# A transformer step on eight cores: an early token loop, the order of first loads, small score tiles and two norms rearranged

## The chip, the cores and the metric

One Trainium2 chip, one program on its 8 cores. No core talks to another; each has its own eighth of the prompt's queries and of the sample's. The metric is the device time of the slowest core, in microseconds.

## What is computed

One layer of a streaming encoder, for 1024 prompt frames and 32 sample frames, width 1024, in fp32:

```python
def rms_norm(x, g): return x * rsqrt(mean(x * x) + EPS) * g
qa, ka, va, qb, kb, vb, ga, gb = split(rms_norm(x, g0) @ w_in)   # 8 heads a, 2 kv heads, 8 heads b
oa = sliding window attention (64 frame chunks, 128 back, sinks, relative bias)
# branch b, stick-breaking:
z = qb @ kb.T * SCALE                       # kb, vb: cached rows ahead of the sample's own
log_w = z + reverse_cumsum(where(vis, log_sigmoid(-z), 0))
ob = where(vis, exp(log_w), 0) @ vb
mix = (sigmoid(ga) * (oa @ w_br_a) + sigmoid(gb) * (ob @ w_br_b)) @ w_out
x = x + rms_norm(mix, g1)
x = x + rms_norm((silu(h @ w_gate) * (h @ w_up)) @ w_down, g3),  h = rms_norm(x, g2)
```

Keys and values of the prompt and of the sample are outputs too.

## The kernel before

Everything lies transposed: 128 channels on the partitions, tokens along the columns. The list of tokens has 1056 columns (the core's own block and the one before it first, then the 32 sample frames, then the rest), the core's own queries are 132 columns (`OWN`: 128 prompt, 4 sample). A weight tile is 128 x 1024, 512 KB. Since a fp32 product is slow, most operands are split: ScalarE rounds a tile to its high half (`split_hi`, L567), VectorE makes the low half (`split_lo`, L1317), and TensorE does three products of halves. Loads go through one queue, SP, which stands still at each wait; `load_w(i)` (L482) waits until the tile that had the same place in SBUF is split. There are 17 raw places and 8 of split tiles.

**Front** (to 45 us). `ARRIVAL` gives the order in which the pieces of the first two key tiles (`k00` is pair 0, piece 0, which holds the tiles 0 and 1 of the contraction) and the eight blocks x0 to x7 of the token list are asked for, and in the same order ScalarE and VectorE take them: `x_first` (L579) rounds a block to x_hi, `square` squares the block before it, `x_rest` (L1333) makes x_lo and `add_squares` (L1343) adds the squares up. TensorE does `early_keys(k)` (L890, L895) for both pairs and block k, and ahead of block 7 it sums the added squares over the channels with a matrix of ones, in four column groups of 32 (L915). From that sum come the token scales, `rstd_bc`. Then the small products ka and va (L943).

**Token loop and V product** (to 71 us). `x_norm(k)` (L1387) scales block k in place, `x_first_half` and `x_rest_half(k)` (L635, L1392) split it. In the loop over k VectorE also makes `split_lo(2)` and, at k = 5, the scales of the own tokens and the scaled ka and va (`kva_scaled`); behind it `k_scale`, six instructions, scales the keys. TensorE meanwhile does half of the V product for all tiles of tokens, contraction block by block (L964, L951), then turns va (L972).

**Slots** (77 to 198 us). `ITEMS` are 14 attention items: four of branch A, `As` (sample), four of branch B, `Bs` (sample, slot 9), four more of B. In slot n TensorE does the scores of item n, then units of projections (`BESIDE`), turns the weights of item n-1 (`turn`, L1156, L1152) and weighs the values with them. VectorE and ScalarE run the same slots by lists of their own: `stick(n)` (the scans, L1506, and the product, L1512), evictions, and `SPLITS[n]` weight tiles. The first slots also split the early keys (`k_first`, `k_rest`). The rows of z of the sample item of B are 8 heads x 4 queries = 32 rows, from `qz_b`, which is zero outside a head's own part (L1108 to L1111).

**Behind the slots.** The branch product, `m32`, the output product in fp32 (L1259); per output tile VectorE scales own tokens (`xog`, L1603), splits two weight tiles, scales the mix (L1609) and adds the squares (L1589), which TensorE sums (`added_sum`, L1247 and L1249). `keep_busy` (L880) fills the time until the root and its reciprocal are there. Then x1g in four pieces of two tiles (L1626, L1628), rounded by ScalarE (L831) and taken by the first gate and up tiles (L1274). x1 itself follows (L1634, L1636), its squares are summed at L1240, and the gate and up products run in pairs with VectorE until 291 us, then the down product.

Of the kernel before, what the change touches and what calls it, by code (L numbers as in the profile page):

```python
# [8 lines left out]
ALU = mybir.AluOpType  # L9
# [50 lines left out]
K_PIECES = [(0, 2), (2, 4), (4, 8)]  # L60
W_PLACES = 8
# [5 lines left out]
ARRIVAL = ["k00", "x0", "k10", "x1", "k01", "k11", "x2", "x3", "k02", "k12", "x4", "x5", "x6", "x7"]  # L67
# [98 lines left out]
def build(nc, x_list, x_own, w_stream, gains, consts, sinks, rel_bias, onehot, cache_ka, cache_va, cache_kb,  # L166
# [3 lines left out]
    with ExitStack() as outer:  # L170
# [25 lines left out]
        RAW_AT, W_AT = 154752, 171136  # L196
# [23 lines left out]
        wgt_s = tiny("wgt_s", [SROWS, BKEYS])  # L220
        fail_s = tiny("fail_s", [SROWS, BKEYS + 1])
# [28 lines left out]
        xog = at("xog", [P, KT, OWN], V_AT + 26880)  # L250
# [10 lines left out]
        v_parts = at("v_parts", [P, 2 * P], HEADS_AT + 28704)  # L261
# [17 lines left out]
        va = at("va", [P, 4, P], SUMS_AT + 3 * piece)  # L279
        ka_hi = at("ka_hi", [P, 2 * P], SUMS_AT + 3 * piece + 2048, F32R)  # L280
        ka_lo = at("ka_lo", [P, 2 * P], SUMS_AT + 3 * piece + 3072, F32R)
# [181 lines left out]
        def _(sp):  # L463
# [80 lines left out]
            sp.wait_ge(pv_done, FIRST_B)  # L544
            sp.dma_start(cvb[:, :, :], cache_vb).then_inc(cache_b_loaded, 16)
# [12 lines left out]
        def _(act):  # L558
# [102 lines left out]
            def v_evict(n):  # L661
# [8 lines left out]
                if t == 2:  # L670
                    need(act, folded, half)
                    act.activation(v_parts[:, :], src, ACT.Copy, scale=DROP).then_inc(v_out, 1)
                    return
# [50 lines left out]
            def item(n):  # L724
# [13 lines left out]
                elif kind == "Bs":  # L738
                    act.wait_ge(z_done, through(n))
                    act.wait_ge(edges, 1)  # L740
                    z = z_bank[0:SROWS, 1, 0:BKEYS]
# [9 lines left out]
            def turned_out(n):  # L751

                kind = ITEMS[n][0]
                if kind in ("As", "Bs"):
                    b = kind == "Bs"
                    act.wait_ge(turned, through(n))
                    act.activation(wt_s[0:DEC, 2 * b, :], turn_bank[0:DEC, 0, 0:SROWS], ACT.Copy)
                    m = 2 if b else 1
                    act.activation(wt_s[:, 2 * b + 1:2 * b + 1 + m, :],
                                   turn_bank[:, 0, SROWS:(1 + m) * SROWS].rearrange("p (m s) -> p m s", m=m), ACT.Copy).then_inc(wt_out, 1)  # L760
# [16 lines left out]
            for n in range(N_ITEMS + 2):  # L777
# [12 lines left out]
                if n < 2:  # L790
                    for c in range(3):
                        k_first(n, c)
# [35 lines left out]
            for n in range(4):  # L828
# [1020 lines left out]
```

## Time and profile before

| | us |
|---|---|
| median of 3 runs | 346.15 |
| shortest and longest run | 328.21, 347.79 |
| the profiled execution | 328.09 |
| span of its slowest core, core 2 | 326.1 |
| spans of the eight cores | 322.4 to 326.1 |
| TensorE matmuls busy (core 2) | 308.7 |
| VectorE, ScalarE busy | 261.2, 214.1 |

The span runs from the first to the last instruction of a core. Times in the views are microseconds from the start of the span of the core named. In a timeline a line is one or several equal instructions in a row; the bracket at its end is the idle time of that engine ahead of it and what ended it. A fp32 matmul shows as two.

### The profile page before, as it was taken

How to read it: one execution, taken by the hardware profiler on the slowest of the kernel's cores; microseconds unless marked ns; L12 is line 12 of the kernel's file. 1: busy time of each engine (PE TensorE's matmuls, PEld its weight loads, DVE VectorE, ACT ScalarE, POOL GpSimd, SP SyncE). 2: the span in 40 equal slices, each digit the busy share in tenths (PEclk: the TensorE clock that was granted, in tenths of full speed). 3: DMA queues.
4: the chain of work that ended last, by engine and by line, in shares of the span. 5: the costliest groups of instructions: out<-in, count | busy, mean ns of one | idle time of the engine just before them, and what ended most of it. 6: DMA issues, size and time to landing. Idle time of an engine off the chain costs nothing.

```text
span 326.1 us, 8769 instructions; the slowest of 8 cores (322.4 to 326.1 us)
## 1 busy us (share of the span) xinstructions
PE 308.7 (95%) x3753; PEld 280.4 (86%) x3753; DVE 261.2 (80%) x371; ACT 214.1 (66%) x348; POOL 8.9 (3%) x17
## 2 busy tenths in 40 slices
PE   8998999989999999999999999999999999999991
PEld 8897887768986786888789799989999999999991
DVE  1499899878645725699876796898699999989954
ACT  3699654378555444879566778632798888789911
POOL 0000000001011110200000000000000000000000
PEclk9999999999999999999999999999999999999996
DMA  6994438885710225693999649789999999999201
GB/s 161 306 327 168 131 85 162 76 255 201 245 52 22 64 66 177 225 258 125 311 304 333 261 130 293 285 255 297 307 324 308 336 339 329 338 292 332 110 4 66
DMA packets 22014, 70.61 MB, mean 217 GB/s; under 512 B 2776, under 2 KB 5400, under 8 KB 21976
## 3 DMA queue, kind: packets, MB, share of 16 engines
q1 hardware_dynamic: 21976, 70.05, 69.9%
q8 instruction: 30, 0.49, 0.6%
q14 instruction: 8, 0.07, 0.0%
HBM read 68.26 MB, written 1.79 MB: 215 GB/s over the span
## 4 chain that ended last, share of the span: by engine, by line
PE 51%; DVE 26%; ACT 10%; DMA 6%; issue 6%; SPq 1%; ACTq 0%; DVEq 0%
DVE w L1317 14%; PE bank L985 10%; PE bank L964 7%; PE bank L1049 7%; PE bank L1040 7%; PE bank L988 5%; DMA w_raw<-in_w_stream 3%; DMA x_raw<-in_x_list 3%; DVE square_sum L1343 2%; PE bank L1135 2%; ACT w L567 2%; PE bank L1201 2%; PE bank L1022 2%; ACT wgt L748 1%; ACT wt L766 1%
## 5 line engine op out<-in xcount | busy, mean ns | idle before, releaser
L1317 DVE SCALAR_TENSOR_TENSOR w<-w_raw,w 128x1024 f16<-128x1024 f32 x100 | 118.7, 1216 | 8.8 <-ACT w L567 8.8
L567 ACT ACTIVATE w<-w_raw 128x1024 f16<-128x1024 f32 x100 | 101.6, 1052 | 2.4 <-DMA w_raw<-in_w_stream 2.0
L985 PE MATMUL bank<-xn,w 128*128 128x132 f16 x960 | 65.0, 220 | 0.0
L985 PEld LDWEIGHTS bank<-xn,w 128*128 128x128 f16 x960 | 57.5, 97 | 2.1 <-issue 1.6
L988 PE MATMUL bank<-xn,w 128*128 128x132 f16 x480 | 37.8, 220 | 0.0
L988 PEld LDWEIGHTS bank<-xn,w 128*128 128x128 f16 x480 | 30.2, 97 | 0.0
L964 PE MATMUL bank<-w,x 128*128 128x256 f16 x192 | 22.7, 273 | 2.1 <-issue 1.4
L985 PE MATMUL bank<-act,w 128*128 128x132 f16 x352 | 23.8, 220 | 0.0
L964 PEld LDWEIGHTS bank<-w,x 128*128 128x128 f16 x192 | 18.0, 98 | 5.4 <-issue 1.6
L1049 PE MATMUL bank<-x,w 128*128 128x384 f16 (+1 forms) x144 | 22.5, 313 | 0.0
L1506 DVE TENSOR_TENSOR_SCAN fail<-fail 128x512 f32<-128x512 f32 x16 | 19.2, 1239 | 4.1 <-ACT fail L749 4.0
L1040 PE MATMUL bank<-w,x 128*128 128x256 f16 x192 | 21.8, 273 | 0.0
L985 PEld LDWEIGHTS bank<-act,w 128*128 128x128 f16 x352 | 21.2, 97 | 0.0
L1040 PEld LDWEIGHTS bank<-w,x 128*128 128x128 f16 x192 | 18.5, 98 | 2.7 <-issue 0.2
L1049 PEld LDWEIGHTS bank<-x,w 128*128 128x128 f16 x144 | 14.0, 98 | 7.0 <-issue 0.2
L635 ACT ACTIVATE x<-x_raw,gain_lift 128x1056 f16<-128x1056 f32 x8 | 9.4, 1176 | 11.0 <-DVE x L1392 10.9
L1333 DVE SCALAR_TENSOR_TENSOR x_lo<-x_raw,gain,x_hi 128x1056 fp32r<-128x1056 f32 x8 | 10.5, 1315 | 7.1 <-ACT x_hi L579 7.1
L1259 PE MATMUL bank<-m,w_raw 128*128 128x132 f32 x128 | 14.6, 276 | 0.0
L1259 PEld LDWEIGHTS bank<-m,w_raw 128*128 128x128 f32 x128 | 14.5, 190 | 0.0
L1530 DVE SCALAR_TENSOR_TENSOR k_lo<-bank,k_hi 128x384 fp32r<-128x384 f32 (+1 forms) x6 | 3.1, 524 | 14.1 <-ACT k_hi L703 14.1
L812 ACT ACTIVATE sq<-bank 128x132 f32<-128x132 f32 x16 | 4.5, 281 | 15.0 <-PE bank L1259 7.7
L988 PE MATMUL bank<-act,w 128*128 128x132 f16 x176 | 13.9, 220 | 0.5 <-DVE w L1317 0.5
(225 smaller groups left out, 516.6 us busy)
## 6 DMA issues: line engine op xcount, KB each, us to landing
w_raw<-in_w_stream SPq DMA_DIRECT2D x114, 512.0 KB, 9.1
x_raw<-in_x_list SPq DMA_DIRECT2D x8, 528.0 KB, 10.8
bias<-rel_scratch SPq DMA_DIRECT2D x1, 1024.0 KB, 20.3
out_kb<-k_near SPq DMA_DIRECT2D x1, 576.0 KB, 3.0
own<-in_x_own SPq DMA_DIRECT2D x1, 528.0 KB, 6.4
w_raw<-in_w_stream SPq DMA_DIRECT2D x4, 128.0 KB, 7.6
w_raw<-in_w_stream SPq DMA_DIRECT2D x2, 256.0 KB, 10.8
ckb<-in_cache_kb SPq DMA_DIRECT2D x1, 512.0 KB, 5.1
```

The costliest lines, as they stand in the source:

```text
L567: act.activation(w16[:, w_place(i), 0, :, :], w_raw[raw_place(i)][:, :, :], ACT.Copy, scale=W_LIFT).then_inc(w_hi_done, 1)
L635: act.activation(x16[:, k, 0, :], x_lifted(k), ACT.Copy, scale=gain_lift[:, k:k + 1]).then_inc(x16_hi, 1)
L964: last = pe.matmul(v_bank(t)[0:r, :].rearrange("r (n d) -> r n d", n=2), x16[:, k, xm, OFF[t]:OFF[t] + r], w16[:, T_V:T_V + 2, wm, k, :], ...
L985: pe.matmul(acc_of(s), w16[:, place, 0, s, :], x[:, m, k_of(s), :], start=first_of(s) and m == 0, stop=False)
L988: last = pe.matmul(acc_of(s), w16[:, place, 1, s, :], x[:, 0, k_of(s), :], start=False, stop=last_of(s) and not wait_rest)
L1022: last = pe.matmul(to[:, 0:OWN], w_raw[place][:, k, :], h_own[:, k, :], start=(k == 0), stop=(k == KT - 1))
L1040: last = pe.matmul(to[0:r, 0:2 * P].rearrange("r (n d) -> r n d", n=2), x16[:, k, xm, OFF[n]:OFF[n] + r], w16[:, w_place(T_V_MORE):w_place ...
L1049: last = pe.matmul(to[:, 0:width], w16[:, w_place(i), wm, k, :], x16[:, k, xm, at_:at_ + width], start=(k == 0 and m == 0), stop=(k == KT ...
L1259: last = pe.matmul(acc(e), w_raw[place][:, k, :], m32[:, k, :], start=(k == 0), stop=(k == KT - 1))
L1317: dve.scalar_tensor_tensor(w16[:, w_place(i), 1, :, :], w_raw[raw_place(i)][:, :, :], W_LIFT, w16[:, w_place(i), 0, :, :], ALU.mult, ALU.s ...
L1333: dve.scalar_tensor_tensor(x_lo[:, k, :], x_raw[:, k, :], gain[:, 0, k:k + 1], x_hi[:, k, :].bitcast(F32), ALU.mult, ALU.subtract).then_in ...
L1506: done = dve.tensor_tensor_scan(f, f, f, fail[:, head, 513:514] if far else 1.0, ALU.mult, ALU.min)
```

## The change

- First loads: `x1` is asked for ahead of `k10`. TensorE does blocks 0 and 1 for pair 0, then for pair 1.
- Square sums: VectorE no longer adds the last block's squares; TensorE sums the added squares and the last squares in two calls each, into the same place.
- Token loop: nothing but `x_norm` and `x_rest_half` is left in it. Splits 2 and 3, the own scales and the scaled ka and va follow it. `k_scale` moves to slots 0 and 1, `k_first` and `k_rest` one slot later. Waits that stood for the scaled keys and the normed tokens go with it.
- The B sample item: scores of each pair go to a column group of their own (32 rows each of 128), the mask first; its turns take 128 rows and the copies behind pick the rows that count.
- `xog` is made in slots 12 and 13, four instructions each, instead of in the output loop; it gets another place in SBUF.
- x1g is made, rounded and taken in five pieces of 1, 1, 2, 2 and 2 tiles; ten filler calls instead of twelve.

The diff, cut to its core (places in SBUF, and the waits that only name the new pieces, are left out):

```diff
+X1_PIECES = [(0, 1), (1, 2), (2, 4), (4, 6), (6, 8)]
-ARRIVAL = ["k00", "x0", "k10", "x1", "k01", "k11", "x2", "x3", "k02", "k12", "x4", "x5", "x6", "x7"]
+ARRIVAL = ["k00", "x0", "x1", "k10", "k01", "k11", "x2", "x3", "k02", "k12", "x4", "x5", "x6", "x7"]
@@ sync
             load_w(9)
-            sp.wait_ge(k_scaled, 6)
-            sp.wait_ge(x_normed, KT)
-            sp.wait_ge(own_reversed, 1)
             sp.dma_start(va[:, 3, :], cache_va).then_inc(cache_a_loaded, 16)
             for i in range(10, 19):
                 load_w(i)
+            sp.wait_ge(k_scaled, 6)
             sp.wait_ge(more_hi, 4)
@@ scalar
-            act.wait_ge(k_scaled, 6)
             act.wait_ge(kva_scaled, 2)
-            act.wait_ge(own_reversed, 1)
-            act.wait_ge(x_normed, KT)
             act.activation(ka_hi[:, :], ka_near[:, 0:2 * P], ACT.Copy).then_inc(ka_hi_done, 1)
...
-                if n < 2:
+                if 1 <= n < 3:
                     for c in range(3):
-                        k_first(n, c)
+                        k_first(n - 1, c)
@@ tensor
+            def early_first(p, k):
+                j = next(j for j, (a, b) in enumerate(K_PIECES) if a <= k < b)
+                pe.wait_ge(xhi_done, k + 1)
+                pe.wait_ge(kw_lo, 2 * j + p + 1)
+                for m, w in enumerate((w_hi, w_lo)):
+                    for c, (at_, width) in enumerate(CHUNKS):
+                        pe.matmul(k_bank(p, c)[:, 0:width], w[:, p, k, :], x_hi[:, k, at_:at_ + width],
+                                  start=(k == 0 and m == 0), stop=False)
...
             keep_busy(bank[3][:, 0, :], 22)
-            for k in range(5):
+            for p in range(2):
+                for k in range(2):
+                    early_first(p, k)
+                    early_rest(p, k)
+            for k in range(2, 5):
                 early_keys(k)
...
-            pe.wait_ge(sq_summed, KT - 1)
-            for own_part in (True, False):
+            for own_part, first in ((True, True), (True, False), (False, True), (False, False)):
+                if own_part and first:
+                    pe.wait_ge(sq_summed, KT - 2)
+                elif own_part:
+                    pe.wait_ge(squared, KT)
                 for g in range(4):
-                    last = pe.matmul(..., ones[:, 0:DEC], square_sum[:, at_:at_ + width], start=True, stop=True)
+                    last = pe.matmul(..., ones[:, 0:DEC],
+                                     square_sum[:, at_:at_ + width] if first else squares[:, (KT - 1) % 2, at_:at_ + width],
+                                     start=(own_part and first), stop=not first, skip_group_check=True)
...
                 elif kind == "Bs":
+                    pe.matmul(z_bank[:, 1, 0:DEC], ident_r[:, :], hide[:, P:], start=True, stop=False, skip_group_check=True)
                     for p in range(PAIRS):
-                        pe.matmul(z_bank[0:SROWS, 1, 0:DEC], qz_b[:, p, :], k_near[:, p, 2 * P:NEAR], start=(p == 0), stop=False)
-                    pe.matmul(z_bank[0:SROWS, 1, 0:DEC], ident_r[:, 0:SROWS], hide[:, P:], start=False, stop=True)
+                        pe.matmul(z_bank[DEC * p:DEC * (p + 1), 1, DEC:BKEYS], qz_b[:, p, :], ckb[:, p, :], start=False, stop=True, skip_group_check=True)
                     for p in range(PAIRS):
-                        last = pe.matmul(z_bank[0:SROWS, 1, DEC:BKEYS], qz_b[:, p, :], ckb[:, p, :], start=(p == 0), stop=(p == PAIRS - 1))
+                        last = pe.matmul(z_bank[DEC * p:DEC * (p + 1), 1, 0:DEC], qz_b[:, p, :], k_near[:, p, 2 * P:NEAR], start=False, stop=True, skip_group_check=True)
...
-            keep_busy(turn_bank[:, 0, :], 12)
+            keep_busy(turn_bank[:, 0, :], 10)
-            for ks in range(4):
-                pe.wait_ge(h_16, ks + 1)
+            for i, (a, b) in enumerate(X1_PIECES):
+                pe.wait_ge(h_16, i + 1)
@@ vector
-            add_squares(KT - 1)
...
-                if k == 4:
-                    split_lo(2)
-                if k == 5:
-                    ... own_scale, ka_near and va_near
             x_rest_half(KT - 1)
-            for p in range(2):
-                for c in range(3):
-                    k_scale(p, c)
+            split_lo(2)
             split_lo(3)
+            ... own_scale, ka_near and va_near
...
-                if 1 <= n < 3:
+                if n < 2:
                     for c in range(3):
-                        k_rest(n - 1, c)
+                        k_scale(n, c)
+                if 2 <= n < 4:
+                    for c in range(3):
+                        k_rest(n - 2, c)
...
                 for _ in range(splits):
                     split_lo(w_next)
                     w_next = next_split(w_next)
+                if n in (12, 13):
+                    dve.wait_ge(pv_done, ITEMS.index(("Bs", 0)) + 1)
+                    for j in range(4 * (n - 12), 4 * (n - 12) + 4):
+                        dve.scalar_tensor_tensor(xog[:, j, :], own[:, j, :], gain[:, 2, j:j + 1], own_scale[:, :],
+                                                 ALU.mult, ALU.mult).then_inc(xog_ready, 1)
...
             for j in range(KT):
-                dve.scalar_tensor_tensor(xog[:, j, :], own[:, j, :], gain[:, 2, j:j + 1], own_scale[:, :],
-                                         ALU.mult, ALU.mult).then_inc(xog_ready, 1)
...
-            for n in range(4):
-                ks = slice(2 * n, 2 * n + 2)
-                dve.tensor_tensor(x1g[:, ks, :], mixgg[:, ks, :], over(0, 2), ALU.mult).then_inc(x1_step, 1)
+            for n, (a, b) in enumerate(X1_PIECES):
+                ks = slice(a, b)
+                dve.tensor_tensor(x1g[:, ks, :], mixgg[:, ks, :], over(0, b - a), ALU.mult).then_inc(x1_step, 1)
```

## Rows read from the trace of the kernel before

**Rows 1.** Busy us (instructions) by stage, core 2: PE, PEld, DVE, ACT, POOL, PEclk, DMA share, GB/s.

```profile
233.00:291.00 58.00, 57.80 (x1000) 57.62 (x997) 56.36 (x75) 47.99 (x64) 0.00 (x0) 1.00 1.00 325
...
319.00:326.10 7.10, 0.49 (x2) 0.30 (x2) 3.95 (x7) 0.50 (x2) 0.00 (x0) 0.65 0.21 76
sum 326.10, PE 308.70 PEld 280.42 DVE 261.16 ACT 214.11 POOL 8.89; mean PE 22.05 PEld 20.03 DVE 18.65 ACT 15.29 POOL 0.63
```

**Rows 2.** Timeline of PE, the front: start, us, line, operands, count, idle before it.

```profile
1.08 8.16 PE L880 MATMUL bank<-ones 128*128 128x132 f32 x44 [1.08 <-DVE epst L1321]
...
12.77 0.75 PE L890 MATMUL bank<-x_hi,w_hi 128*128 128x288 f32 x3 [0.65 <-ACT x_hi L579]
...
15.76 0.65 PE L890 MATMUL bank<-x_hi,w_hi 128*128 128x288 f32 x3
...
32.52 0.70 PE L915 MATMUL bank<-square_sum,ones 128*32 128x256 f32 x16 [1.45 <-DVE square_sum L1343]
33.15 0.76 PE L890 MATMUL bank<-x_hi,w_hi 128*128 128x288 f32 x3
```

**Rows 3.** Timeline of ACT, the first arrivals.

```profile
6.29 1.18 ACT L579 ACTIVATE x_hi<-x_raw,gain 128x1056 fp32r<-128x1056 f32 x1 [2.51 <-DMA x_raw<-in_x_list]
8.68 0.42 ACT L572 ACTIVATE w_hi<-w_raw 128x256 fp32r<-128x256 f32 x1 [1.22 <-DMA w_raw<-in_w_stream]
11.54 1.18 ACT L579 ACTIVATE x_hi<-x_raw,gain 128x1056 fp32r<-128x1056 f32 x1 [2.44 <-DMA x_raw<-in_x_list]
```

**Rows 4.** Timeline of PE, the V product.

```profile
46.53 2.79 PE L964 MATMUL bank<-w,x 128*128 128x256 f16 x24
...
49.48 2.79 PE L964 MATMUL bank<-w,x 128*128 128x256 f16 x24
...
68.97 1.91 PE L964 MATMUL bank<-w,x 128*128 128x256 f16 x16 [1.42 <-issue]
```

**Rows 5.** Timeline of PE of core 6, the same place.

```profile
67.81 1.91 PE L964 MATMUL bank<-w,x 128*128 128x256 f16 x16 [1.70 <-issue]
```

**Rows 6.** DMA: queue (packets, MB, share), then an issue by line (KB, us to landing).

```profile
q8 instruction: 30, 0.49, 0.6%
...
bias<-rel_scratch SPq DMA_DIRECT2D x1, 1024.0 KB, 20.3
```

**Rows 7.** Timeline of PE, the B sample scores and what follows.

```profile
156.92 0.44 PE L1108 MATMUL bank<-k_near,qz_b 128*32 128x32 f32 x8
...
159.27 1.09 PE L985 MATMUL bank<-xn,w 128*128 128x132 f16 x16
```

**Rows 8.** Timeline of DVE, then PE, slot 13 and the last turn.

```profile
189.66 2.46 DVE L1506 TENSOR_TENSOR_SCAN fail<-fail 128x512 f32<-128x512 f32 x2
192.15 1.22 DVE L1512 TENSOR_TENSOR wgt<-wgt,fail 128x1024 f32<-128x1024 f32 x1
...
193.76 1.04 PE L1156 MATMUL bank<-cst,wgt 128*128 128x128 f32 x8
```

**Rows 9.** Timeline of DVE, ACT and PE, output norm and first gate tiles.

```profile
219.38 0.35 DVE L1603 SCALAR_TENSOR_TENSOR xog<-own,gain,own_scale 128x132 f32<-128x132 f32 x1
222.49 0.43 DVE L1626 TENSOR_TENSOR x1g<-mixgg,inv 128x264 f32<-128x264 f32 x1
225.39 0.43 DVE L1628 TENSOR_TENSOR x1g<-x1g,xog 128x264 f32<-128x264 f32 x1
...
219.53 0.28 ACT L812 ACTIVATE sq<-bank 128x132 f32<-128x132 f32 x1 [1.26 <-PE bank L1259]
...
220.35 0.46 PE L1247 MATMUL bank<-sq,ones 128*128 128x132 f32 x2 [0.85 <-DVE sq L1589]
220.87 2.86 PE L880 MATMUL bank<-ones 128*128 128x132 f32 x24
223.99 3.87 PE L1274 MATMUL bank<-xn,w 128*128 128x132 f16 x64 [0.26 <-ACT xn L831]
230.96 2.02 PE L1240 MATMUL bank<-sq,ones 128*128 128x132 f32 x16
```

More of the change, by code:

```diff
@@ L670, in v_evict @@
                 if t == 2:
+                    act.wait_ge(x16_lo, KT)
                     need(act, folded, half)
@@ L1149, in turn @@
                     if kind in ("As", "Bs"):
-                        src = wgt_s if kind == "Bs" else pr_s
+                        src, rows = (wgt_s, P) if kind == "Bs" else (pr_s, SROWS)
                         for m, (at_, width) in enumerate(((0, DEC), (DEC, P), (DEC + P, P))[:3 if kind == "Bs" else 2]):
-                            last = pe.transpose(turn_bank[0:width, 0, m * SROWS:(m + 1) * SROWS], src[:, at_:at_ + width], ident[0:SROWS, 0:SROWS])
+                            last = pe.transpose(turn_bank[0:width, 0, m * rows:(m + 1) * rows], src[:, at_:at_ + width], ident[0:rows, 0:rows])
                     else:
@@ L1268, in _ @@
                 pe.wait_ge(w_lo_done, split_no(T_GU + 2 * f + n) + 1)
-            for ks in range(4):
-                pe.wait_ge(h_16, ks + 1)
+            for i, (a, b) in enumerate(X1_PIECES):
+                pe.wait_ge(h_16, i + 1)
                 for f, n in firsts:
-                    for k in range(2 * ks, 2 * ks + 2):
+                    for k in range(a, b):
                         for half in range(2):
@@ L1277, in _ @@
                 for k in range(KT):
-                    pe.wait_ge(h_split, k // 2 + 1)
+                    pe.wait_ge(h_split, next(i for i, (a, b) in enumerate(X1_PIECES) if a <= k < b) + 1)
                     last = pe.matmul(acc(E_GU + f, n), w16[:, w_place(T_GU + 2 * f + n), 0, k, :], xn[:, 1, k, :],
@@ L1623, in _ @@
             dve.wait_ge(xog_ready, KT)
[L1624 to L1626 removed]
+            for n, (a, b) in enumerate(X1_PIECES):
+                ks = slice(a, b)
+                dve.tensor_tensor(x1g[:, ks, :], mixgg[:, ks, :], over(0, b - a), ALU.mult).then_inc(x1_step, 1)
                 dve.wait_ge(x1_step, 2 * n + 1)
                 dve.tensor_tensor(x1g[:, ks, :], x1g[:, ks, :], xog[:, ks, :], ALU.add).then_inc(x1_step, 1)
[L1629 to L1630 removed]
+            for n, (a, b) in enumerate(X1_PIECES):
+                ks = slice(a, b)
                 dve.wait_ge(h_16, n + 1)
@@ L1757, in core_consts @@
     out[:, 2 * P + TILES] = NEG if c == 0 else 0.0
-    j, r = np.arange(DEC)[None, :], np.arange(SROWS)[:, None] % DQ
+    j, r = np.arange(DEC)[None, :], i[:, None] % DQ
     out[:, 2 * P + TILES + 1 + DEC:] = i[:, None] % DEC == np.arange(DEC)[None, :]
-    out[:SROWS, 2 * P + TILES + 1:2 * P + TILES + 1 + DEC] = np.where((j > r) & (j < DQ * (c + 1)), 0.0, HIDE)
+    out[:, 2 * P + TILES + 1:2 * P + TILES + 1 + DEC] = np.where((j > r) & (j < DQ * (c + 1)), 0.0, HIDE)
     return out
```

81 lines of the change are left out of this document (38 added, 43 removed).

## The prediction

> **What bounds the kernel now.** Read the busy times by stage first, and their sum [rows 1]: TensorE works 308.7 of 326.1 us, so only about 17 us of the span can be won without giving it less work. From 233 to 291 us TensorE and VectorE are both busy to within 2 us, so whatever moves the start of that stage moves the end. Then the view of who waited for whom, with TensorE's timeline beside it, gives the gaps that an edit can close. Three of them touch the change: TensorE waits 1.45 us for the last square sum [rows 2], 1.42 us in the V product for nothing that the profile shows [rows 4], and 0.85 us for the added squares at the output norm [rows 9]. In the slots it waits only shortly, for ScalarE's copies of turned weights. The token norm loop of VectorE is not among them: after the first matmul of the V product its only stop is the one of 1.42 us.
>
> The rows are of core 2, the slowest: span 326.1 us, execution 328.09 us, so 2.0 us lie around the span. That execution is 0.04% under the shortest of the three runs shown (328.21) and 5.2% under their median (346.15). The sum is made for an execution like the profiled one.
>
> **Front: x1 ahead of k10, and the last squares left to TensorE.** x0, k10 and x1 are taken up at 6.29, 8.68 and 11.54 us [rows 3]. From x1's arrival to key tile 7 (33.15) it is now 21.6 us, through ScalarE and the VectorE chain; TensorE had finished tile 6 1.45 us before the sum came [rows 2]. After: TensorE does pair 0 of tiles 0 and 1, then pair 1, and pair 1 needs k10's low half. That is queued behind x1's work: x_hi 1.08, square 0.98, k10 high 0.46, k10 low 0.43, together 3.0 us after x1's new arrival. Then pair 1 of two tiles, 2.9 (a tile, both pairs, takes 15.76 - 12.77 = 2.99), tiles 2 to 6 15.3 (15.76 to 32.52 - 1.45), and the square sums. These were 8 calls in 0.63 us (32.52 to 33.15) and are 16, so 1.3. Sum 22.5 us after x1. VectorE, without its last add of 1.25 us, is no longer last. So the front costs 0.9 us less what x1 gains by going first. Bounds of that gain: nothing, if the slowest part of x1 lands where it did; 2.4 us, the whole of 6.29 to 8.68, if k10 held the queue that long. By bytes, k10's 128 KB of the 656 KB that arrive in 5.25 us are worth 1.0. I take 0.8, near the bytes and a little under, since later transfers were in flight at the same time. Front: +0.1 us (-1.5 to +0.9).
>
> **Bare token loop.** VectorE's loop ends about 2 us sooner (one split and four small instructions fewer in it), but nothing waits for it: TensorE passes the V tiles back to back, one in 2.95 us [rows 4], without a wait for VectorE after the first matmul. Moved behind the loop are split 2, own scale, ka and va; the readers of va stand behind the whole V product. Load 6 waits for split 2 and goes out some 10 us later, and loads 8 and 7 are queued behind it on SP. They lay behind the bias transfer anyway, which takes 20.3 us [rows 6]. The cache row of va is loaded sooner, as its wait for the scaled keys goes. The key scaling (6 instructions) goes to slots 0 and 1, and its high and low halves a slot later each; they are due at slot 5, and VectorE and ScalarE stand idle in these slots while TensorE does the V, K and gate units. The high half of ka waits for va only. All of this: 0, hidden by TensorE's V product. Bounds: 0 and +1, if load 6 came so late that ScalarE, which takes it before the V evictions, kept them waiting.
>
> **What the front does to the stop at 67.5 us.** Core 2 stops for 1.42 us after the second matmul of the fourth V tile of the last k, and resumes at 68.97 [rows 4]; six of the eight cores stop at that same instruction, for 0.8 to 1.7 us (the longest is [rows 5]). The profile names no releaser, and it shows a queue of the kind "instruction": 30 transfers, 0.49 MB, 16 KB each [rows 6]. I read the stop as TensorE's next block of instructions arriving late behind the slow bias transfer. Then its end is tied to the bias transfer, which starts where it did, while its beginning is tied to a count of instructions. The change puts 8 more fp32 calls ahead of that point; such a call is two matmuls and two weight loads, so 32 instructions. The V product runs 54 of them in 2.95 us [rows 4], so the block ends 32 x 2.95 / 54 = 1.75 us sooner and this much more work is left when the stop ends. Term: +1.75 us. Bounds: -1.4, the stop gone, and +1.75.
>
> **B sample scores in column groups.** Now 9 calls from 156.92 to 159.27, 2.35 us [rows 7]. After: the hide matmul, four of 256 columns and four of 32 columns, each in its own quarter of the columns. The square sums of [rows 2] are this mix: 4 calls of 256 and 4 of 32 columns, 128 rows by 32 columns, in 0.63 us. With 0.13 for the hide matmul, 0.76: saves 1.6. The turn of the sample item is of 128 rows instead of 32: about 0.1 more. ScalarE's chain follows, as it stands idle until these scores come. Term: -1.5 (bounds 0 and -1.6). The Trainium skill, TensorEngine Tiling (Array Packing), Key Properties and Instruction Overhead, says that changing the tiling mode drains the engine and that a matmul costs some 60 cycles at the least, so the 32 column calls gain nothing from being small. By its rule the saving would be smaller than the share of columns says; the row of the square sums already holds both, and agrees with about 0.08 us a call.
>
> **Scaled tokens in the last slots.** Eight instructions, 0.35 us long and 0.27 apart since each overlaps the next, leave the output norm [rows 9]. In the norm TensorE now gets the sixth add at 220.35; without them VectorE is through by 218.9, and the last square (ScalarE, 219.53 + 0.28) decides: the two matmuls end 0.7 sooner. But four stand at the end of slot 12, between its second split and the scan of slot 13, which starts at 189.66 with VectorE idle for under 0.15 [rows 8]. The scan moves by 0.9; the turn behind it starts at 193.76, with 0.25 of slack behind the end of the product at 193.37. TensorE waits 0.6. The four of slot 13 delay splits 36 and 37 by about 2 us, and the last o_split lands just as it is read. Both ends: +0.6 -0.7 = -0.1 (bounds -0.7 and +0.9).
>
> **Smaller first pieces.** x1g starts at 222.49, the first matmuls at 223.99, t0 + 1.50 [rows 9]. Four pieces of two tiles end at 225.39 + 0.43 = 225.82, so a piece takes VectorE 0.82; one tile, at half the elements, I put at 0.54. With 0.28 and 0.42 on ScalarE and 0.14 to TensorE the pieces are ready at t0 + 1.08, 1.62, 2.58, 3.40 and 4.22. TensorE needs 0.48 a tile, so it starts 0.4 sooner, waits for the third piece, and ends the 64 matmuls 0.15 later than now. VectorE has two more adds and one more low half, and x1 is later by 0.38: the norm sums at 230.96, now ready with 0.05 to spare, start 0.3 later. That is the start of the stage from 233 us in [rows 1]. Term: +0.3 (0 to +0.4). Two filler calls fewer change nothing, as TensorE waits there.
>
> **Sum.** +0.1 +1.75 -1.5 -0.1 +0.3 = +0.6: 328.09 + 0.6 = 328.7 us.
>
> **Rivals.** (a) The stop does not grow, or goes. For it: its cause is not in the profile, and loads 6 and 8 no longer stand in the queue from 53 us on. Against: it is at one instruction in six cores. Time: 328.7 - 1.75 = 327.0, down to 325.6 with the stop gone too. The Trainium skill, Runtime: NRT & Kernel Launch, Instruction fetch mechanics, says that blocks of 256 instructions are fetched ahead and the crossing is mostly hidden; the 1.42 us of core 2 speak against that here. (b) Slower: the stop grows to 3.2 us and TensorE's clock falls in it. Now the 16 matmuls behind the stop run as fast as those ahead of it [rows 4], and the granted clock is 0.65 over the last 7 us, after the last matmul [rows 1]. The filler at the start took 185 ns a matmul (44 in 8.16) [rows 2] against 119 for the same form later (24 in 2.86) [rows 9]: 66 ns x 44 = 2.9 us lost until the clock was up. Once more here: 331.6. It decides where the stop outlasts the 1.70 us that left the clock up [rows 5]. (c) The column groups do not overlap: 330.2; against it stand [rows 2]. (d) x1 comes 2.0 us sooner and not 0.8: 327.5.
>
> **How the numbers follow.** Chances: forecast 0.42, (a) 0.33, (b) 0.10, (c) 0.05, (d) 0.10. The undisturbed range is 324.5 to 332.0 and holds these; the upper end given is 348.5, as two of three runs of the same program were 18 and 20 us longer than the profiled one, which no term above touches, and the time asked for may be of that kind (346.15 + 0.6 = 346.8). About 2% is what a measurement of this kernel can tell from no change. No case reaches 6.6 us either way by itself; (a) with (d) gives 324.3, (b) with (c) 333.1. So faster 0.07, within 2% 0.87, slower 0.06.
>
> **What would show it.** Key tile 7 near 33.2 us and TensorE, not VectorE, last before the square sums; these 1.3 us long. The stop in the V product near 65.7 us, some 3.2 us, ending near 69 as before. B sample scores in 0.8 us. A new wait of 0.6 at the last turn, L1156; the norm's 0.85 wait gone. First gate matmuls t0 + 1.08 with a wait for the third piece. The forecast is wrong if the stop has another cause or x1 lands where it did.

## The result, and the profile after

The changed kernel takes 324.38 us (median of six executions; 323.89 to 325.39 without the disturbed one). The ratio to the kernel before is 0.9897, 95% interval [0.9863, 0.9932], and in a second comparison on another chip 0.985 [0.9828, 0.9873]. So the change makes the kernel 1.0 to 1.5% faster. That is inside the 2% band, but it is not the small loss that I forecast: 324.38 lies just under the end of the range at 324.5, and 4.3 us under the 328.7 predicted. Single executions of both kernels also came out 16 to 20 us longer, with some cores at a lower granted clock; ratios leave those out.

The profiled execution took 324.42 us against 328.09. Its slowest core is core 5 (322.3 us), where it was core 2 (326.1 us); the eight spans lie within 1.9 us of each other, before within 3.7.

The busy time by stage, core 5 of the changed kernel (columns as in [rows 1]):

```profile
...
229.10:287.10 58.00, 57.88 (x1001) 57.66 (x998) 56.40 (x76) 47.96 (x64) 0.00 (x0) 1.00 0.99 324
...
315.30:322.30 7.00, 0.40 (x2) 0.20 (x2) 3.95 (x7) 0.40 (x2) 0.00 (x0) 0.67 0.21 77
sum 322.30, PE 307.56 PEld 279.76 DVE 261.71 ACT 214.34 POOL 9.09; mean PE 76.89 PEld 69.94 DVE 65.43 ACT 53.58 POOL 2.27
```

The gate stage is the same as in [rows 1] and starts some 3.9 us sooner. TensorE has 1.1 us less work, and the rest of the 3.8 us is waits that are gone. Nothing behind 233 us changed, so the gain has to be found ahead of it. To do that I cut TensorE's timeline of every core at the same marks in each kernel:

```
stretch of TensorE's timeline (us)          before        before   after         after
                                            core 2  mean of 8      core 5  mean of 8
start to key tile 7                          33.15      32.39       31.57      31.54
V product                                    25.16      24.76       24.76      23.73
start of B sample scores to last turn        36.84      36.84       35.89      35.89
last turn to output product                  11.12      10.95       10.67      10.67
end of output product to next norm sums      11.64      11.53       11.17      11.17
sum of the differences                                              -3.85      -3.47
spans                                       326.1      324.7       322.3      321.3
```

The end of the output product is where its last matmul has been passed on, 0.18 us ahead of the end that the timeline shows. The stretches between these, 113.0 us of TensorE's work together and the 95 us behind, moved by 0.1 us at most. Where the stop of [rows 4] and [rows 5] stood, seven of the eight cores now run through. TensorE's timeline of core 0 there, and then of core 5, the one that still stops:

```profile
62.76 2.79 PE L983 MATMUL bank<-w,x 128*128 128x256 f16 x24
65.48 0.29 PE L970 MATMUL bank<-w,x 128*32 128x256 f16 x3
65.70 2.14 PE L983 MATMUL bank<-w,x 128*128 128x256 f16 x18
```

```profile
62.62 1.16 PE L983 MATMUL bank<-w,x 128*128 128x256 f16 x9
64.80 1.80 PE L983 MATMUL bank<-w,x 128*128 128x256 f16 x15 [1.02 <-issue]
```

The front, core 5: ScalarE's first arrivals [rows 3], and TensorE's timeline at the square sums [rows 2]:

```profile
7.03 1.18 ACT L579 ACTIVATE x_hi<-x_raw,gain 128x1056 fp32r<-128x1056 f32 x1 [3.16 <-DMA x_raw<-in_x_list]
9.11 1.18 ACT L579 ACTIVATE x_hi<-x_raw,gain 128x1056 fp32r<-128x1056 f32 x1 [0.91 <-DMA x_raw<-in_x_list]
11.18 1.01 ACT L572 ACTIVATE w_hi<-w_raw 128x256 fp32r<-128x256 f32 x3
```

```profile
30.44 0.64 PE L932 MATMUL bank<-square_sum,ones 128*32 128x256 f32 x8
30.90 0.61 PE L932 MATMUL bank<-squares,ones 128*32 128x256 f32 x8
31.33 0.24 PE L932 MATMUL bank<-square_sum,ones 128*32 128x32 f32 x8
31.39 0.25 PE L932 MATMUL bank<-squares,ones 128*32 128x32 f32 x8
31.57 0.75 PE L891 MATMUL bank<-x_hi,w_hi 128*128 128x288 f32 x3
```

x1 is taken up 2.08 us behind x0, ahead of k10. TensorE goes into the square sums without a wait (it waited 1.45 us), and they take 1.13 us for 0.63. TensorE's timeline of core 5 at the B sample scores [rows 7], the last turn [rows 8], and the output norm [rows 9]:

```profile
154.92 0.28 PE L1127 MATMUL bank<-hide,ident_r 128*128 128x32 f32 x1
155.13 0.64 PE L1129 MATMUL bank<-ckb,qz_b 128*32 128x256 f32 x8
155.59 0.24 PE L1131 MATMUL bank<-k_near,qz_b 128*32 128x32 f32 x8
155.76 1.09 PE L1004 MATMUL bank<-xn,w 128*128 128x132 f16 x16
...
190.81 1.09 PE L1176 MATMUL bank<-cst,wgt 128*128 128x128 f32 x8 [0.38 <-DVE wgt L1526]
...
201.48 14.62 PE L1279 MATMUL bank<-m,w_raw 128*128 128x132 f32 x128
215.94 0.39 PE L1267 MATMUL bank<-sq,ones 128*128 128x132 f32 x2
...
219.53 1.08 PE L1294 MATMUL bank<-xn,w 128*128 128x132 f16 x16 [0.32 <-ACT xn L833]
220.90 2.96 PE L1294 MATMUL bank<-xn,w 128*128 128x132 f16 x48 [0.28 <-ACT xn L833]
```

The scores take 0.84 us (154.92 to 155.76), the new wait at the last turn is there (0.38 us in the line; the stretch with it is 0.54 longer than without, see below), the 0.85 us in front of the norm's first sums is gone, and the gate matmuls wait again in front of the third piece.

### The profile page after: what moved, and what is told of

Same layout as the page of the kernel before. It is cut to its first block, busy times and chain, and to the rows that moved or that the text cites. A ratio compares the mean times of both kernels' runs of the same rounds, so it can differ in the third digit from the quotient of the medians.

```text
span 322.3 us, 8804 instructions; the slowest of 8 cores (320.4 to 322.3 us)
## 1 busy us (share of the span) xinstructions
PE 307.6 (95%) x3765; PEld 279.8 (87%) x3765; DVE 261.7 (81%) x373; ACT 214.3 (66%) x349; POOL 9.1 (3%) x17
## 4 chain that ended last, share of the span: by engine, by line
PE 67%; DVE 21%; ACT 8%; issue 4%; ACTq 0%; DVEq 0%
DVE w L1337 11%; PE bank L1004 10%; PE bank L983 7%; PE bank L1068 7%; PE bank L1059 7%; PE bank L1007 5%; PE bank L891 5%; PE bank L1279 4%; PE bank L882 3%; PE bank L898 2%; PE bank L1221 2%; PE bank L1155 2%; ACT w L567 2%; PE bank L1094 2%; DVE fail L1520 1%
## 5 line engine op out<-in xcount | busy, mean ns | idle before, releaser
L1068 PE MATMUL bank<-x,w 128*128 128x384 f16 (+1 forms) x144 | 22.5, 313 | 0.0
L1059 PE MATMUL bank<-w,x 128*128 128x256 f16 x192 | 21.8, 273 | 0.0
L1004 PEld LDWEIGHTS bank<-act,w 128*128 128x128 f16 x352 | 21.2, 97 | 0.1
L768 ACT ACTIVATE wt<-bank 128x512 f32<-128x512 f32 x20 | 11.1, 600 | 2.2 <-PE bank L1176 2.2
## 6 DMA issues: line engine op xcount, KB each, us to landing
x_raw<-in_x_list SPq DMA_DIRECT2D x8, 528.0 KB, 10.1
bias<-rel_scratch SPq DMA_DIRECT2D x1, 1024.0 KB, 19.6
```

Source lines behind the costliest of these rows:

```text
L768: act.activation(wt[:, n % 2, 4 * j:4 * j + 4, :], turn_bank[:, j, :].rearrange("p (m q) -> p m q", m=4), ACT.Copy).then_inc(wt_out, 1)
L1004: pe.matmul(acc_of(s), w16[:, place, 0, s, :], x[:, m, k_of(s), :], start=first_of(s) and m == 0, stop=False)
L1059: last = pe.matmul(to[0:r, 0:2 * P].rearrange("r (n d) -> r n d", n=2), x16[:, k, xm, OFF[n]:OFF[n] + r], w16[:, w_place(T_V_MORE):w_place ...
L1068: last = pe.matmul(to[:, 0:width], w16[:, w_place(i), wm, k, :], x16[:, k, xm, at_:at_ + width], start=(k == 0 and m == 0), stop=(k == KT ...
```

## The experiments

Except for the last two, each time given is that of one execution, and the argument rests on the stretches of its eight cores. The kernel before, run beside these, took 328.08 to 330.21 us.

Two theories of the stop stood against each other after the result. The block theory: TensorE's next block of instructions is asked for at a fixed count of its instructions, and comes late when it has to wait behind the bias transfer. The queue theory (Q in the expectations): loads 6 and 8, which the change sends out 10 us later, were what made it late. A third guess, C in the expectations, is any other reason.

**Split 2 back in the loop**, so that loads 6 and 8 go out early again:

```
-            split_lo(2)
+                if k == 4:
+                    split_lo(2)
```

> The changed kernel with one edit undone: split 2 stands in the token loop again, at k = 4, so that loads 6 and 8 are issued near 52 us and not near 62. Theory Q (the block of instructions is late because loads 6 and 8 are queued behind the bias transfer by the time it is asked for): the stop in the V product is back in most of the eight cores, ends where it did in the kernel before (21.8 to 23.7 us after the V product starts), and is longer than there by some 1.7 us, as the same count of instructions is reached sooner; the V product takes 25 to 27 us in such a core and not 23.58. Theory C (the stop went for another reason, such as the new count of instructions or the new timing of the front): the V product stays at 23.58 us in seven cores of eight.

324.12 us, and the V product takes 23.58 us in all eight cores. So the later loads are not needed for the stop to go (loads 6 and 8 go out 7.6 us into the V product, as in the kernel before, and not at 18.1).

**The kernel before, with loads 6, 8 and 7 held back** (in effect 6 and 8, which move from 7.6 to 18.6 us into the V product; load 7 goes out at 22.3 us either way):

```
             sp.dma_start(cka[:, :], cache_ka).then_inc(cache_a_loaded, 16)
+            sp.wait_ge(x16_lo, KT)
             for i in (6, 8, 7):
```

> The kernel before with one edit: SP waits for the last split token tile before loads 6, 8 and 7, so they go out near 64 us instead of 53. Theory Q: the stop in the V product, which six of eight cores showed, is gone or in at most two cores; V product 23.58 us there instead of 24.5 to 25.4, spans 1 to 2 us shorter in those cores, unless load 6 then keeps ScalarE waiting. Theory C: six cores or so still stop for 0.8 to 1.7 us.

327.63 us. The stop doesn't go, it shrinks: three cores still stop (V product 24.35, 24.35 and 23.79 us), the mean of eight falls from 24.76 to 23.80. The bias transfer ends 19.4 us into the V product on the mean and not 20.3. In all eight cores the block still comes with the end of the bias transfer (18.7 to 19.9 us in). Later loads are enough to take most of the stop away, by a shorter bias transfer, but leave its cause in place.

**The kernel before, with 32 more instructions of TensorE ahead:**

```
-            keep_busy(bank[3][:, 0, :], 22)
+            keep_busy(bank[3][:, 0, :], 30)
```

> The kernel before with 30 filler calls at the start instead of 22, which puts 16 matmuls and 16 weight loads, 32 instructions, ahead of the V product as the change does, and nothing else. If the stop stands at a count of instructions and its end is tied to the bias transfer (the forecast's step): it begins 1.75 us sooner in the V product, after 20.2 us instead of 22.0, it is 1.75 us longer (2.6 to 3.4 us in six cores, and near 1 in the other two), and the V product takes 26 to 27 us. If the stop has another cause: it stays at 0.8 to 1.7 us and after 22.0 us. Theory Q expects the first of these too, as loads 6 and 8 are where they were.

329.88 us. Four cores stop, their V product up to 2.06 us longer than 23.58, and four don't at all; the mean of eight is 24.14, for 24.76. In core 3 the stop begins 20.25 us into the V product (66.55 - 1.90 - 44.40); in core 2 of the kernel before it is 22.0 (68.97 - 1.42 - 45.55). TensorE's timeline of core 3, then of core 1:

```profile
63.06 1.59 PE L964 MATMUL bank<-w,x 128*128 128x256 f16 x13
66.55 1.36 PE L964 MATMUL bank<-w,x 128*128 128x256 f16 x11 [1.90 <-issue]
```

```profile
63.49 2.79 PE L964 MATMUL bank<-w,x 128*128 128x256 f16 x24
66.22 0.29 PE L951 MATMUL bank<-w,x 128*32 128x256 f16 x3
```

32 instructions move the stop's beginning by 1.75 us, as worked out in the prediction, but whether there is one is decided core by core. The trace's transfer records sort the cores: where the bias transfer's first packet moves 3.92 to 4.40 us into the V product, the block comes with its end (18.1 to 19.6); where it moves at 4.50 to 5.85, the block comes during it (10.8 to 16.0). That is the race theory, tested below: what counts is whether the block is asked for before or after that transfer's packets begin to move.

**The changed kernel with the old square sums** (8 calls, VectorE adds the last squares):

```
-            for own_part, first in ((True, True), (True, False), (False, True), (False, False)):
+            pe.wait_ge(sq_summed, KT - 1)
+            for own_part in (True, False):
...
+            add_squares(KT - 1)
```

> The changed kernel with the square sums as before: VectorE adds the last squares too, and TensorE makes 8 calls in place of 16, so 32 fewer of its instructions stand ahead of the V product. Race theory (the next block of instructions is asked for at a fixed count of instructions; asked for before the bias transfer begins it gets through, else it comes at that transfer's end): the count is reached about 5.8 us into the V product, behind the start of the bias transfer at 4 to 5 us. So the block lands at the end of the bias transfer in most cores, as in the kernel before, and the stop of 0.8 to 1.7 us is back in at least four of eight; V product 24.4 to 25.4 us there. Rival (the count of instructions has nothing to do with it; the loads that were moved did it): no stop, 23.58 us in the V product, in seven or eight cores. The sums' part by itself: TensorE waits again 0.3 to 1.3 us for VectorE's last add and the sums take 0.63 in place of 1.12 us, key tile 7 starts 0 to 0.8 us later than in the changed kernel.

325.13 us. The block comes with the end of the bias transfer in all eight cores (17.7 to 19.2 us into the V product), as the race theory says. But only two cores stop, for 0.42 and 0.15 us: my four or more was wrong, since the later loads let the bias transfer end at 19.2 us on the mean, just before TensorE needs the block. So the later loads, with the old sums, leave 0.07 us of stop on the mean here and 0.22 in the kernel before. The changed kernel's instructions without the later loads (the run with split 2 back) leave none, but the 32 fillers in the kernel before left 0.56: there the request fell in the midst of the transfer's starts, and the changed kernel's comes some 0.4 us sooner (20.25 against 19.82 us for the stop's beginning). The sums: TensorE waits again for VectorE, up to 1.64 us, and key tile 7 is at 31.8 us on the mean, 0.3 later.

**The kernel before, with the bias transfer held back for the third low half:**

```
             sp.wait_ge(rel_stored, 64)
+            sp.wait_ge(x16_lo, 3)
```

> The kernel before, with one wait more: the bias transfer goes out only when the third low half of the hidden weights' split is done, some 7 us into the V product and not 4 to 6. Nothing is done to TensorE's instructions. Race theory: the block is asked for at about 6.2 us into the V product, now ahead of the bias transfer, so no core waits for that transfer's end, the V product takes 23.58 us in all eight cores, and the slowest core ends 0.5 to 1.5 us sooner, unless the first item of attention then waits for the bias. Rival (the stop comes from whatever stands in the queues and is tied to the transfer's end): the transfer ends 2 to 3 us later, and so does the stop, now 3 to 4 us long.

329.65 us. The wait is over 3.8 us into the V product, the transfer starts at 4.9 to 5.8 and not at 7, so it still starts ahead of the count; it ends 1.1 us later (21.4 on the mean), and now the V product of all eight cores is 0.2 to 3.2 us longer than 23.58. The race wasn't reversed, but the stop follows the transfer's end. TensorE's timeline of core 7, and the stretches around it:

```profile
68.34 2.70 PE L965 MATMUL bank<-w,x 128*128 128x256 f16 x16 [2.24 <-issue]
```

```profile
65.00:68.30 3.30, 1.10 (x11) 0.56 (x9) 3.30 (x10) 2.31 (x3) 0.00 (x0) 1.00 1.01 324
68.30:70.30 2.00, 1.96 (x14) 1.59 (x14) 1.33 (x2) 1.01 (x2) 0.00 (x0) 0.75 0.80 267
70.30:72.30 2.00, 2.00 (x11) 1.53 (x10) 0.00 (x0) 2.00 (x6) 0.00 (x0) 0.50 0.93 258
```

The 16 matmuls behind this stop take 2.70 us for 1.91: the granted clock falls to 0.50, its lower level of 1.2 GHz.

**The same with the fourth low half:**

```
             sp.wait_ge(rel_stored, 64)
+            sp.wait_ge(x16_lo, 4)
```

> The kernel before, with the bias transfer held back until the fourth low half of the hidden weights' split, which VectorE writes 6.4 us into the V product; as waiting for the third (3.8 us) let the transfer start at 4.9 to 5.8 us, this one starts at 7.5 to 8.5, behind the instruction count at which the race theory puts the request (about 6.2 us). Race theory: the block is no longer behind the transfer, arrives well before the transfer's end in all eight cores, and the V product takes 23.58 us in all eight, though the transfer ends some 2.5 us later than in the run that waited for the third. Rival (the stop is tied to the transfer's end whatever the order of the two): the stop is 3 to 6 us long, the V product 27 to 29 us.

Now the bias transfer starts at 7.6 to 8.3 us. In all eight cores the block comes at 6.2 to 6.8 us, ahead of it, and the V product takes 23.58 us in all eight, although the bias transfer ends at 24.1 us on the mean. The DMA queues of core 1 from the V product's start (44.7) to 52.5 us have one transfer in q8, the queue of [rows 6]; in the kernel before, core 2, there is none from 45.6 to 66 us:

```profile
q1 hardware_dynamic: 359, 1.29, 44.3%
q8 instruction: 1, 0.02, 1.0%
```

```profile
q1 hardware_dynamic: 1580, 2.56, 77.9%
q14 instruction: 1, 0.01, 0.1%
```

This settles the cause: nothing of TensorE's was changed, the transfer ends later than in any other run, and the stop is gone. It is no gain though, 331.38 us: the weight loads queued behind the bias transfer are late, ScalarE waits 4.53 us for one, and TensorE for the V evictions behind it (waits of core 1, 66 to 162 us):

```profile
PE bank L986 <- ACT v L675: 2.8, 1, 2.8
...
PE bank L1032 <- ACT v_parts L673: 0.9, 1, 0.9
```

**The changed kernel with the old order of arrival** and the old order of tiles 0 and 1:

```
-ARRIVAL = ["k00", "x0", "x1", "k10", ...
+ARRIVAL = ["k00", "x0", "k10", "x1", ...
```

> The changed kernel with the order of arrival and TensorE's order of the first two key tiles as before (k10 ahead of x1, both pairs tile by tile). By the forecast the new order gains 0.8 us of arrival and gives some of it back to the wait for k10: key tile 7 starts at about the same time, within 0.3 us. Rival (x1 was held up by k10 by more, and the wait for k10 is short): key tile 7 starts 0.6 to 1.5 us later than in the changed kernel. The race with the bias transfer isn't touched by it, as TensorE's instructions are the same in number and the transfer starts on VectorE's and SP's own course: no stop in most cores.

323.65 us. x1 is taken up at 10.1 us (mean of eight) against 9.1, and the stretch from there to key tile 7 is 21.3 us against 22.5. Key tile 7 is at 31.3 on the mean, 0.2 sooner than with x1 first: what x1 gains goes to the wait for k10.

**The changed kernel with the scaled tokens back in the output loop:**

```
-                if n in (12, 13):
-                    for j in range(4 * (n - 12), 4 * (n - 12) + 4):
...
             for j in range(KT):
+                dve.scalar_tensor_tensor(xog[:, j, :], own[:, j, :], gain[:, 2, j:j + 1], own_scale[:, :],
```

> The changed kernel with the eight scaled token instructions back in the output loop, none in slots 12 and 13. By the forecast's step: from the start of the B sample scores to the last turn 35.3 us instead of 35.9 (the wait of 0.4 to 0.6 at the last turn is gone), and from the end of the output product to the norm's sums 0.8 us of wait for VectorE's added squares instead of none. Together 0.1 to 0.4 us longer than the changed kernel. If the slots hide the eight instructions: the first part stays at 35.9 and the kernel is 0.7 us longer.

324.99 us. From the B sample scores to the last turn it takes 35.35 us in place of 35.89, so the turn's wait is the scaled tokens' price, as worked out. In front of the norm TensorE waits 0.6 to 0.8 us in four cores, but 1.5 to 2.3 in those whose weight splits run late. Core 3, TensorE:

```profile
216.72 0.47 PE L1267 MATMUL bank<-sq,ones 128*128 128x132 f32 x2 [2.33 <-DVE sq L1606]
```

There VectorE is behind by its splits, without idle time from 205 us on, and all eight instructions stand in the way, not only the last: the stretch is 2.16 us longer than in the changed kernel, which is 8 x 0.27.

**The scaled tokens two slots sooner:**

```
-                if n in (12, 13):
+                if n in (10, 11):
```

> The changed kernel with the eight scaled token instructions at the ends of slots 10 and 11, where VectorE stands idle for 0.9 and 1.8 us, in place of 12 and 13, where it doesn't. If the wait of 0.55 us at the last turn is theirs, the stretch from the B sample scores to the last turn falls from 35.89 to 35.35 us (as in the run that had them back in the output loop), and the stretch from the end of the output product to the next norm sums stays at 11.17 us, so the whole is 0.5 us shorter. Rival (the low splits behind them in slots 12 and 13 made the wait, or it moves to slots 10 and 11): 35.7 to 35.9 us.

324.10 us. The last turn comes at 35.35 us, so the wait came from their place in slots 12 and 13. But in cores 1, 4 and 7 a wait of 0.6 to 1.2 us comes in front of the norm, as VectorE's splits run late again with everything in front of them 0.5 us sooner. What makes them late there I didn't separate. The whole is not measurably better.

**Even pieces:**

```
-X1_PIECES = [(0, 1), (1, 2), (2, 4), (4, 6), (6, 8)]
+X1_PIECES = [(0, 2), (2, 4), (4, 6), (6, 8)]
```

> The changed kernel with the normed tokens in four pieces of two tiles, as before, and not in five with two of one tile. Forecast: the small pieces let the gate matmuls start 0.4 us sooner but bring the norm sums 0.3 us later; so here the stretch from the output norm's sums to the next norm's sums is 0.3 to 0.55 us shorter than the changed kernel's 11.15 us. Rival (smaller pieces do what they are for): it is the same or up to 0.3 longer. The end moves with it, as all behind it is the same.

From the end of the output product to the next norm sums it takes 10.96 us on the mean in place of 11.17: the small pieces cost 0.2 us. Core 3's gate matmuls start 0.4 us later than with small pieces, and have one wait:

```profile
218.47 3.87 PE L1294 MATMUL bank<-xn,w 128*128 128x132 f16 x64 [0.71 <-ACT xn L833]
```

The execution's 325.30 us is one core's late start (key tile 7 at 34.2 us in core 6).

**Old arrival and even pieces together**, beside the changed kernel once more on the same chip:

> The changed kernel with the order of arrival (and TensorE's order of tiles 0 and 1) and the four even pieces as before: the two parts that by the single runs cost a little in place of gaining. From the stage means: key tile 7 some 0.2 us sooner, the stretch from the output product's end to the next norm sums 10.96 in place of 11.17 us; together 0.4 us, or 0.12%, under the changed kernel on the same chip, ratio to the kernel before some 0.001 lower. No stop in the V product in at least seven cores. Rival (the 0.2 us of the arrival is scatter of the first transfers): only the 0.2 us of the pieces is left, which the five rounds can't tell from nothing.

> The changed kernel itself, beside the run above on the same chip. Ratio to the kernel before 0.986 to 0.993. Stages: V product 23.58 us in at least six of eight cores, from the B sample scores to the last turn 35.9 us, output product's end to norm sums 11.17 us. If one core more than one stops in the V product, its bias transfer begins under 4 us into the V product.

323.37 us (323.15 to 323.62) against 324.41 (324.13 to 325.04): the first has ratio 0.9814 [0.9792, 0.9835] to the kernel before, the second 0.985 [0.9828, 0.9873], just under the 0.986 expected at the least. The version without these two parts is the fastest, by 1.0 us, where 0.4 was expected. The stage means account for 0.3 of it (key tile 7 at 31.27 against 31.34, the norm stretch 10.96 against 11.20); the slowest core of the profiled execution is 0.6 us shorter. The remaining 0.4 are between executions, and I leave them open. All sixteen cores had a V product of 23.58 us.

## Why the prediction was wrong

**The stop: the step that failed.** The prediction had the facts of the stop right: a late block of instructions, at a fixed count, behind the bias transfer. The step was: "its end is tied to the bias transfer ... while its beginning is tied to a count of instructions", hence +1.75 us. The stop's beginning moved as said (1.75 us sooner with 32 instructions). But the request for the block is tied to the count too. In the kernel before the request came, by my estimate, some 6.2 us into the V product (the time at which the block arrives when nothing is ahead of it), after the bias transfer had started at 4.0 to 5.5. Moved by 1.75 us the request is at 4.4, just where the run with 32 more instructions divides: cores whose transfer started at 4.40 and under stopped, from 4.50 on they didn't. In the changed kernel the stop that is left begins 19.8 us into the V product (64.80 - 1.02 - 43.96), 2.2 us sooner than before (some 40 instructions at 54 in 2.95 us, where the prediction counted 32), which puts the request near 4.0; only core 5, whose transfer started at 3.95, has it. In the other seven the transfer started 0.1 to 1.6 us later than that, and the block doesn't come at once: it starts 8.6 to 17.0 us into the V product, during the transfer, which is still soon enough. Measured: -1.0 us on the mean, where I had +1.75. On the mean of eight cores this term is 2.8 of the 4.3 us missed, the front 0.95 and the waits at the end of this section 0.3. Between the two slowest cores, which the sum was made for, it is 2.15 (one still stops), and the front 1.7. The stop's second cause, that the bias transfer ends about 1 us sooner without loads 6 and 8 beside it, I had noted for rival (a) as an argument and given no size; by itself it takes the mean from 24.76 to 23.80.

The Trainium skill, Runtime: NRT & Kernel Launch, Instruction fetch mechanics, has blocks fetched ahead with the crossing mostly hidden. The trace agrees for most crossings: of some 30 blocks of core 2 only two go with a wait of TensorE without a releaser, this one and one of 0.31 us (see the end of this section). Here the block is asked for some 16 us before it is needed (6.2 and 22.0), which hid every fetch but those that stood behind the transfer of 15 us.

**The front** was forecast at +0.1 and measured at -0.85 on the mean, -1.6 between the slowest cores. The length from x1 to key tile 7 is the 22.5 us worked out, on the mean of the cores in both executions of the changed kernel. Two sizes were off. x1 gains 1.1 us of arrival and not 0.8 (1.0 and 1.3 against the two runs with the old order); and the old stretch from x1 to key tile 7 is 21.8 us on the mean where I took core 2's 21.6, so the chain grows by 0.7 and not 0.9. That makes -0.4 in place of +0.1. The rest of the 0.85 is scatter of the first transfers: the kernel before's own front lay between 31.7 and 32.4 us (means of eight cores) in different executions. Within it, the new sums gain 0.6 (the stretch is 21.2 with the old arrival) and x1's going first gains nothing.

**B sample scores:** -1.50 measured (2.35 to 0.85), -1.6 worked out and +0.1 for the turn. The sum is right, its two parts are off by 0.1 each: without the scaled tokens the whole stretch to the last turn is 1.50 shorter too (36.85 to 35.35), so the turn's 0.1 doesn't show. The quarters of the columns do overlap.

**Scaled tokens:** the turn's wait is 0.54 (0.6 worked out). Against the run with them back in the output loop the norm gains 0.44 where VectorE is on time and up to 2.16 where its splits are late (0.7 worked out), so there the move is worth +0.1 in an undisturbed core and -0.5 on the mean of eight, for the -0.1 forecast. From the kernel before to the changed one the two stretches moved by -0.95 and -0.36 on the mean, where the terms together had -0.9 and -0.4: VectorE was late in one of eight cores of the kernel before, and in four of that run.

**Small pieces:** +0.2 (0.3 worked out); the start at t0 + 1.11 (219.53 - 218.42), 1.08 worked out, and the wait for the third piece are as said. **Bare token loop:** 0 by itself, right (the 86.2 us from the V product to the B sample scores are the same to 0.02 on the mean), but its late loads are the second cause above.

**The rivals.** (a) is what happened, in its far form with the stop gone, and with a part of (d) beside it; I gave 324.3 for the two and left it outside the range. (b) has a real mechanism: behind stops of 2.09 and 2.24 us in the run with the bias transfer a little later the granted clock fell to 0.50, but not behind one of 2.25 in another core. It costs about 1.8 us (V product 0.9 and the stretch to the B sample scores 0.9 longer in core 7), not 2.9. (c) fell.

**Not in the prediction:** the 0.3 us (0.45 in the slowest core) between the last turn and the output product. By the traces these waits are a second stop of the same kind. In the kernel before three cores wait at one instruction, L1079, for 0.3 to 0.7 us with no releaser. TensorE's timeline of core 4 there:

```profile
202.30 0.28 PE L1079 MATMUL bank<-o,w 128*128 128x132 f16 x2
203.24 0.29 PE L1079 MATMUL bank<-o,w 128*128 128x132 f16 x2 [0.67 <-issue]
```

The block of instructions in q8 ends 1.3 to 1.4 us ahead of the first matmul behind the wait (201.86 us in core 4); behind the stop in the V product it was 1.0 to 1.4 us. It ends 7.8 to 8.6 us behind the start of the last turn, and the later it ends, the longer the stretch (10.6 to 10.9 us where it ends by 7.9, 11.1 to 11.5 from 8.2 on). In the changed kernel it ends 2.2 to 4.5 us behind that start, and no core waits. The count of instructions ahead moves it here too: with the old square sums in the changed kernel, 32 fewer, it ends 5.5 to 8.7 us behind, and three cores wait, for up to 1.07 us; with 32 more in the kernel before, it ends 4.2 to 7.4 us behind, and one core waits, for 0.42 us. So the gain is, as far as these runs tell, one more effect of the instruction count, and not one that anything in the change aimed at. What makes the block late at this place I didn't test.

## What to carry to other kernels

A stall with no releaser at a fixed instruction can be a race between two requests: before moving either, work out when each is issued, not only when the stall begins and ends, and look at the same mark in every core, since cores on both sides of the race show where it is decided. When a wait scatters between cores, price an edit by the latest core and not by the cleanest. An earlier arrival is worth nothing until what it was moved ahead of is followed to its own reader.

## What the runs showed of the hardware

- A block of TensorE's instructions (16 KB) that is asked for behind a 1 MB transfer in 1 KB pieces comes only with that transfer's end, 11 to 15 us later; when that transfer is held back until 7.6 to 8.3 us, it comes ahead of it (6.2 to 6.8 us into the V product in eight of eight cores).
- In between, where the transfer's first packet moves 0.1 to 1.6 us behind the estimated request, the block comes in the course of the transfer, 8.6 to 17.0 us into the V product (seven cores of the changed kernel).
- TensorE goes on 1.0 to 1.7 us after such a block's transfer has ended (nine stops in the kernel before, one in the changed one).
- That transfer's length depends on what else is queued: two weight loads of 512 KB beside it move its end from 19.4 to 20.3 us.
- The granted clock fell to 0.50 behind stops of 2.09 and 2.24 us in a stage that was busy before, and stayed at 1.00 behind one of 1.90 and one of 2.25 us.
